# The order in which a mixture-of-experts stage takes its sixteen experts

## The chip, the cores and the metric

The kernel runs on one core of a Trainium2 chip. The metric is the device time of one execution in microseconds (us). The core has five engines that matter here: PE (matrix products), DVE (vector work), ACT (activations and copies), POOL (GpSimd) and SP (SyncE, which here only issues transfers). They run side by side and wait for each other on semaphores; each takes its own instructions strictly in order. Sixteen DMA engines move data for all of them.

## The reference

The program computes one transformer-like layer for 640 tokens (512 latent, 128 context). Everything up to the second normalisation is untouched by this change. What follows is the mixture of experts:

```python
for e in range(N_EXPERTS):                       # 16 experts
    he = jax.nn.silu(t @ w1[e]) * (t @ w3[e])    # t: (tokens, 1024), w1/w3: (1024, 512)
    y = y + combine[:, e:e + 1] * (he @ w2[e])   # w2: (512, 1024), combine is zero but for 2 experts
x = x + gate2 * y
```

Each token has two experts with a weight other than zero. In float32 an expert's three matrices are 2 MB each, 96 MB for the sixteen.

## The kernel before

**Ahead of the stage.** A long first part computes the attention and convolution branches, the output projection and the router. The router's counts give an order of the experts by size: `expert_at(0)` is the largest, `expert_at(15)` the smallest. Normalised tokens are written to `h2_scratch` and the residual rows to `y_scratch`, both in memory outside the core.

**Tiles of the stage.** The experts are taken in eight couples t = 0 to 7. Couple t has a larger expert a (`expert_at(7 - t)`) and a smaller one b (`expert_at(8 + t)`). Of couples 0 to 5 (`WHOLE = 6`) the *main tile* has 128 slots: 96 tokens of a and 32 of b. In couples 6 and 7 the main tile has a's tokens alone, the second largest and the largest expert. Further tokens of b go into a *half tile* of 64 slots; two neighbouring half tiles (t even, t odd) share one down product. So there are eight main and four half outputs, twelve in all, numbered by `out_main(t)` and `out_half(j)`.

**PE.** For a couple: `main_gate(t)` and `main_up(t)` (L2436; for couples 6 and 7 L2438), `half_gate_up(t)` (L2460, L2461), `hidden_T(t)` (L2470), the transposition of the next gathered tokens (`next_tokens`, L2402), `half_hidden_T(t)` (L2478), `main_down(t)` (L2498, for couples 6 and 7 L2500), and after every odd couple `half_down(t // 2)` (L2512). The last two couples are interleaved by hand: `main_down(6)`, the half product of couple 7, parts of the gate product of couple 7, `half_down(3)`, the rest of gate, up, hidden, `main_down(7)`. `weight_table` (L2414) sums the table of slot weights, five steps, of which two stand before the first gate product and three after it. Each down product n may not write its bank until DVE has read product n - 1 (semaphore `y_gated`).

**SP** issues 48 loads of 2 MB (L659 for gate and up, L663 for down), in one fixed order, each behind the semaphore that says its buffer is free. There are six buffers for gate and up weights and three for down weights. What waits on SP holds up all that stands behind it.

**DVE.** `hidden` (L1886) and `hidden_half` (L1894) multiply; `gate_difference` (L1877) prepares the output gate once; `slot_gates(n)` (L1906) fills one of two buffers `gated`, and for n of 2 or more waits until the rows of output n - 2 are added; `rows_made(n)` (L1914) multiplies the two halves of down product n into that buffer.

**POOL** adds the rows of output n to `y_scratch` with indirect, accumulating DMAs (`add_rows`, L872), called *puts* here: two for a couple's main tile (96 rows by `slot_rows_out`, 32 rows by `slot_rows_b`), two for a half output (64 rows by `slot_rows_out`, 64 by `slot_rows_q`), one for a main tile of one expert. Each put waits until the one before has landed. Behind each output it gathers tokens for a later tile (L840).

**The end.** The last output, couple 7's main tile, is not put. When all puts have landed, POOL gathers its 128 rows from `y_scratch` (L913), DVE multiplies and adds (L1945, L1948), and POOL writes them (L851, L853).

Of the kernel before, what the change touches and what calls it, by code (L numbers as in the profile page):

```python
# [222 lines left out]
TOKEN_TILES = [col for t in range(COUPLES) for col in ((t,) if t % 2 else (t, COUPLES + t // 2))]  # L223
XG = 3


def out_main(t):

    return t + t // 2 if t + 1 < COUPLES else TILES - 1


def out_half(j):

    return 3 * j + 2 if j + 1 < QUADS else TILES - 2


def gate_up_units():

    unit = {}
    for t in range(COUPLES):  # L240
        unit[("gate", "a", t)] = unit[("gate", "b", t - 2)] if t >= 2 else 4 * t
        unit[("gate", "b", t)] = unit[("up", "b", t - 2)] if t >= 2 else 4 * t + 1
        unit[("up", "a", t)] = unit[("gate", "a", t - 1)] if t else 2
        unit[("up", "b", t)] = unit[("up", "a", t - 1)] if t else 3
    return unit


def down_units():

    unit = {("a", 0): 0, ("b", 0): 1, ("a", 1): 2, ("b", 1): 0}  # L250
    for t in range(2, COUPLES):
        first, second = (("b", "a") if t + 1 == COUPLES else ("a", "b"))
        unit[(first, t)] = unit[("a", t - 1)] if t % 2 == 0 else unit[("b", t - 2)]
        unit[(second, t)] = unit[("b", t - 2)] if t % 2 == 0 else unit[("a", t - 1)]
    return unit
# [3 lines left out]
GU_LOADS = [(part, which, t) for t in range(COUPLES)  # L259
            for part, which in ((("gate", "b"), ("gate", "a"), ("up", "b"), ("up", "a")) if t + 1 == COUPLES  # L260
                                else (("gate", "a"), ("gate", "b"), ("up", "a"), ("up", "b")))]
DOWN_LOADS = [(which, t) for t in range(COUPLES) for which in ("ba" if t + 1 == COUPLES else "ab")]
# [22 lines left out]
def build(nc, io):  # L285
# [4 lines left out]
    with ExitStack() as ctx:  # L290
# [279 lines left out]
        def _(sp):  # L570
# [100 lines left out]
            for t in range(COUPLES - 1):  # L671
                a, b = expert_at(COUPLES - 1 - t), expert_at(COUPLES + t)
                if t == 1:
                    sp.wait_ge(s_late, 1)
                if t >= 2:
                    sp.wait_ge(s_half_mm, t - 1)
                load_gate_up("gate", "a", t, a)
                if t == 0:
                    job_done(sp, "wo", 2 * NT - 1)
                load_gate_up("gate", "b", t, b)  # L680
                if t:
                    sp.wait_ge(s_gate_mm, t)
                load_gate_up("up", "a", t, a)
                if t:
                    sp.wait_ge(s_up_mm, t)
                else:
                    sp.wait_ge(s_xg[0], 16)
                    sp.wait_ge(s_outx, 16 * NT + 16)
                load_gate_up("up", "b", t, b)
                if t == 0:  # L690
                    sp.wait_ge(s_x2, 2 * NT)
                    sp.wait_ge(s_last_scaled, 1)
                elif t == 1:
                    sp.wait_ge(s_wtable, NT)
                elif t % 2:
                    sp.wait_ge(s_d, 2 * out_half(t // 2 - 1) + 2)
                elif t:
                    sp.wait_ge(s_d, 2 * out_main(t - 1) + 2)
                load_down("a", t, a)
                if t % 2:  # L700
                    sp.wait_ge(s_d, 2 * out_main(t - 1) + 2)
                elif t:
                    sp.wait_ge(s_d, 2 * out_half(t // 2 - 1) + 2)
                load_down("b", t, b)
            t = COUPLES - 1
            a, b = expert_at(0), expert_at(EXPERTS - 1)
            sp.wait_ge(s_half_mm, t - 1)
            load_gate_up("gate", "b", t, b)
            load_gate_up("gate", "a", t, a)
            sp.wait_ge(s_up_mm, t)  # L710
            load_gate_up("up", "b", t, b)
            load_gate_up("up", "a", t, a)
            sp.wait_ge(s_d, 2 * out_half(t // 2 - 1) + 2)
            load_down("b", t, b)
            sp.wait_ge(s_d, 2 * out_main(t - 1) + 2)
            load_down("a", t, a)
# [25 lines left out]
        def _(pool):  # L742
# [161 lines left out]
            for t in range(COUPLES - 1):  # L904
                add_main(t)
                gather_next(XG + 2 + out_main(t))
                if t % 2:
                    add_half(t // 2)
                    gather_next(XG + 2 + out_half(t // 2))
            add_half(QUADS - 1)  # L910
# [32 lines left out]
        def _(act):  # L943
# [241 lines left out]
            def hidden_T(n):  # L1185
                act.wait_ge(s_HT, n + 1)
                if n:
                    act.wait_ge(s_d, 2 * out_main(n - 1) + 2)
# [17 lines left out]
            tokens_T(1, half=True)  # L1206
            for t in range(COUPLES - 2):
                silu_main(t)
                silu_half(t)
                hidden_T(t)  # L1210
                tokens_T(2 + out_main(t))
                half_hidden_T(t)
                if t % 2:
                    tokens_T(2 + out_half(t // 2), half=True)
            t = COUPLES - 2
            silu_main(t)
            silu_half(t)
            hidden_T(t)
            tokens_T(TILES - 1)
            half_hidden_T(t)  # L1220
            silu_half(t + 1)
            half_hidden_T(t + 1)
            silu_main(t + 1)
            hidden_T(t + 1)
# [13 lines left out]
        def _(dve):  # L1238
# [642 lines left out]
            def hidden(t):  # L1881
                dve.wait_ge(s_up_mm, t + 1)
                dve.wait_ge(s_sg, t + 1)
# [761 lines left out]
```

## Time and profile before

| | us |
|---|---|
| median of 3 runs | 1214.71 |
| lowest | 1213.96 |
| the profiled execution's own time | 1214.03 |
| its span, first to last instruction | 1212.2 |
| granted TensorE clock, mean | 0.985 of full speed |
| PE busy | 1162.1 (96%) |
| DVE busy | 537.4 (44%) |
| ACT busy | 226.0 (19%) |
| POOL busy | 321.2 (27%) |
| read from and written to memory | 192.51 MB, 16.29 MB |

Matrix products are pipelined, so PE's busy share says that it rarely stands idle, not how near it is to its peak. The stage of the experts takes about the last 325 of the 1212 us. All times below are counted from the start of the span.

### The profile page before, as it was taken

What the parts mean: (1) busy time and instruction counts of PE and PEld (TensorE: products, weight loads), DVE (VectorE), ACT (ScalarE), POOL (GpSimd) and SP (SyncE); (2) the same over time, 40 slices, a digit from 0 to 9 for tenths busy, and PEclk for the clock granted to TensorE, in tenths of its full rate; (3) what the DMA queues carried; (4) which work ended last, traced back from release to release, by engine and by line L of the source; (5) the groups of instructions that cost most, each with busy time, mean ns of one, the idle gap of its engine ahead of it and who ended that gap; (6) DMA issues with size and microseconds to landing.
All of it is one profiled execution on the core that took longest, in us unless ns stands there. A gap on an engine that the chain in (4) does not pass through costs nothing.

```text
span 1212.2 us, 14456 instructions
## 1 busy us (share of the span) xinstructions
PE 1162.1 (96%) x5750; PEld 711.3 (59%) x5751; DVE 537.4 (44%) x1047; ACT 226.0 (19%) x478; POOL 321.2 (27%) x269
## 2 busy tenths in 40 slices
PE   4999999999999999999999999999988999999994
PEld 1467677677777777777777777755543333333432
DVE  2463369365596675265334433535582211111121
ACT  3212247322473001100110011002111111111000
POOL 0464700277103233233433333100001021121111
PEclk9999999999999999999999999999978999999998
DMA  9844320022200222222112214641169999999974
GB/s 351 310 153 165 126 79 1 18 71 78 79 1 1 70 70 71 70 70 70 70 70 69 70 70 168 227 143 69 70 261 395 411 410 405 396 404 410 403 304 135
DMA packets 52611, 206.48 MB, mean 170 GB/s; under 512 B 3433, under 2 KB 4009, under 8 KB 46352
## 3 DMA queue, kind: packets, MB, share of 16 engines
q1 hardware_dynamic: 47120, 187.82, 40.1%
q0 software_dynamic: 4672, 15.63, 4.7%
q10 hardware_dynamic: 752, 2.11, 0.4%
q8 instruction: 46, 0.75, 0.3%
q14 instruction: 21, 0.17, 0.0%
HBM read 192.51 MB, written 16.29 MB: 172 GB/s over the span
## 4 chain that ended last, share of the span: by engine, by line
PE 90%; DMA 6%; DVE 2%; issue 1%; ACT 0%; POOL 0%; SPq 0%; POOLq 0%; DVEq 0%
PE psum L2260 35%; PE psum L2066 12%; PE psum L2436 6%; PE psum L2324 6%; PE psum L2460 4%; PE psum L2168 4%; PE psum L2044 4%; PE psum L1986 3%; PE psum L2228 3%; PE psum L2498 3%; PE psum L2512 2%; DMA weight_ring<-in_w 2%; PE psum L2438 2%; PE psum L2202 1%; DMA weight_ring<-in_w_ada 1%; PE psum L2402 1%
## 5 line engine op out<-in xcount | busy, mean ns | idle before, releaser
L2260 PE MATMUL psum<-arena,weight_ring 128*128 128x320 f32 x928 | 256.9, 432 | 0.0
L2260 PEld LDWEIGHTS psum<-arena,weight_ring 128*128 128x128 f32 x928 | 175.9, 190 | 72.7
L765 POOL TENSOR_TENSOR weight_ring<-weight_ring 128x512 f32<-128x512 f32 x80 | 105.0, 1313 | 353.8 <-DMA weight_ring<-in_w_in 202.9
L2260 PE MATMUL psum<-x,weight_ring 128*128 128x320 f32 x640 | 179.5, 432 | 0.0
L2260 PEld LDWEIGHTS psum<-x,weight_ring 128*128 128x128 f32 x640 | 121.1, 190 | 49.6
L766 POOL TENSOR_TENSOR weight_ring<-weight_ring 128x512 f32<-128x512 f32 x80 | 111.2, 1390 | 0.0
L1540 DVE TENSOR_TENSOR arena<-psum,arena 128x320 f32<-128x320 f32 x124 | 59.4, 487 | 91.9 <-PE psum L2260 91.2
L2066 PE MATMUL psum<-weight_ring,x 128*128 128x256 f32 x384 | 88.0, 380 | 0.0
L2436 PE MATMUL psum<-weight_ring,arena 128*32 128x512 f32 x512 | 78.7, 609 | 1.1 <-ACT arena L1170 1.1
L2066 PEld LDWEIGHTS psum<-weight_ring,x 128*128 128x128 f32 x384 | 71.7, 190 | 10.7 <-issue 1.1
L2324 PE MATMUL psum<-weight_ring,arena 128*128 128x512 f32 x160 | 71.8, 596 | 0.0
L2066 PE MATMUL psum<-weight_ring,arena 128*128 128x256 f32 x288 | 67.6, 381 | 0.0
L1540 DVE TENSOR_TENSOR arena<-psum,ropeC 128x320 f32<-128x320 f32 x40 | 19.6, 491 | 102.6 <-PE psum L2260 102.5
L1134 ACT ACTIVATE ropeC<-psum 128x320 f32<-128x320 f32 x28 | 12.2, 437 | 263.7 <-PE psum L2260 231.6
L2066 PEld LDWEIGHTS psum<-weight_ring,arena 128*128 128x128 f32 x288 | 53.3, 190 | 10.8 <-issue 4.3
L1090 ACT ACTIVATE arena<-psum,softmax_stats 128x640 f32<-128x640 f32 x64 | 50.5, 792 | 7.4 <-DVE softmax_stats L1465 7.4
L1465 DVE TENSOR_REDUCE softmax_stats<-psum 128x2 f32<-128x1280 f32 x32 | 47.7, 1490 | 6.7 <-PE psum L2168 6.5
L948 ACT ACTIVATE arena<-psum 128x512 f32<-128x512 f32 (+1 forms) x49 | 26.9, 552 | 123.7 <-PE psum L2081 59.7
L872 POOL DMA_INDIRECT y_scratch<-arena,slot_rows_out x11 | 19.1, 1738 | 111.6 <-DVE arena L1914 68.7
L2324 PEld LDWEIGHTS psum<-weight_ring,arena 128*128 128x128 f32 x160 | 29.3, 190 | 31.2 <-issue 31.1
L2044 PE MATMUL psum<-weight_ring,arena 128*64 128x512 f32 x192 | 44.2, 613 | 2.7 <-ACT arena L959 2.7
L2168 PE MATMUL psum<-arena 64*128 64x128 f32 (+3 forms) x256 | 46.3, 467 | 0.0
(348 smaller groups left out, 1471.4 us busy)
## 6 DMA issues: line engine op xcount, KB each, us to landing
arena<-in_w SPq DMA_DIRECT2D x22, 2048.0 KB, 18.4
weight_ring<-in_w SPq DMA_DIRECT2D x21, 2048.0 KB, 25.4
weight_ring<-in_w_in SPq DMA_DIRECT2D x16, 2048.0 KB, 8.4
arena<-in_w_ada SPq DMA_DIRECT2D x6, 2048.0 KB, 11.5
x<-in_w SPq DMA_DIRECT2D x5, 2048.0 KB, 25.5
weight_ring<-in_w_ada SPq DMA_DIRECT2D x8, 1024.0 KB, 14.3
x<-in_x_sample SPq DMA_DIRECT2D x2, 2048.0 KB, 12.2
weight_ring<-in_w_conv_out SPq DMA_DIRECT2D x2, 2048.0 KB, 7.8
```

The lines of the kernel that those rows point to most:

```text
L765: nc.gpsimd.tensor_tensor(out[:, 0:2], a_[:, 0:2], b_[:, 0:2], op)
L766: nc.gpsimd.tensor_tensor(out[:, 2:4], a_[:, 2:4], b_[:, 2:4], op).then_inc(signal, 1)
L1090: last = A(prob[n % 2][:, c, :], S[:, KEYS * c:KEYS * (c + 1)], ACT.Exp, bias=st[:, c:c + 1], accum_out=st[:, 4 + c:5 + c])
L1465: V.reduce_max(sm[:, 8 * (n % 4):8 * (n % 4) + 2], S2, axis=AX, negate=True).then_inc(s_max, 1)
L1540: return V.tensor_tensor(out, product_psum(q, name), value, add)
L2044: last = mm(ps[LANE * half:LANE * (half + 1), 0:512], hT[:, k, HALF * half:HALF * half + LANE], w, start=(k == 0), stop=(k == KT - 1))
L2066: last = mm(ps[:, 0:256], x_[:, k, :], w_[:, k, :], start=(k == 0), stop=(k == 3))
L2168: last = mm(psum[:, base + KEYS * c + lo:base + KEYS * c + hi], q, kT[64 * c:64 * (c + 1), h, key:key + hi - lo], start=True, stop=True)
L2260: last = mm(product_psum(q, name), w[:, k, :], src[:, k, :], start=(k == 0), stop=(k == 3))
L2324: last = mm(ps[:, 0:512], mixT[:, k, P * i:P * (i + 1)], w[:, k, :], start=(k == 0), stop=(k == KT - 1))
L2436: last = mm(out[rows_, :], xgT[:, k, rows_], (b if lane == 3 else a)[:, k, :], start=(k == 0), stop=(k == KT - 1))
L2460: mm(half_psum[gate:gate + LANE, :], tokens, gate_w[:, k, :], start=(k == 0), stop=(k == KT - 1))
```

## The change

The order of the tiles changes; the set of products, loads and rows does not.

- `FIRST` is couple 6, `LAST` couple 7. The main tile of `FIRST` (second largest expert) is now taken ahead of all couples. Its weights are loads 1 to 3.
- Then come the couples 0 to 5. The half tiles of couples 6 and 7 (the two smallest experts) stand between the down products at the end: half product of couple 6, `half_down(2)`, `main_down(5)`, half product of couple 7, three steps of the last gate product, `half_down(3)`, five steps of it, up, down.
- The outputs are numbered by `OUT_TILES`. Which buffer a load goes to, what it waits for, and the order of the 48 loads follow.
- The three small products that shift index rows (L2525 to L2528 of before) stand ahead of `weight_table`.
- At the end DVE multiplies both halves of the last product before it waits for the gathered rows, and only the two additions stand behind the wait.

```diff
-TOKEN_TILES = [col for t in range(COUPLES) for col in ((t,) if t % 2 else (t, COUPLES + t // 2))]
+FIRST, LAST = COUPLES - 2, COUPLES - 1
+MAINS = [FIRST] + list(range(WHOLE)) + [LAST]
+TOKEN_TILES = [FIRST, 0, COUPLES, 1, 2, COUPLES + 1, 3, 4, COUPLES + 2, 5, LAST, COUPLES + 3]
+OUT_TILES = [FIRST, 0, 1, COUPLES, 2, 3, COUPLES + 1, 4, COUPLES + 2, 5, COUPLES + 3, LAST]
...
+            first = expert_at(LAST - FIRST)
+            load_gate_up("gate", "a", FIRST, first)
+            job_done(sp, "wo", 2 * NT - 1)
+            load_gate_up("up", "a", FIRST, first)
+            sp.wait_ge(s_x2, 2 * NT)
+            sp.wait_ge(s_last_scaled, 1)
+            load_down("a", FIRST, first)
...
+            a, b, small = expert_at(0), expert_at(EXPERTS - 1), expert_at(EXPERTS - 2)
+            t = WHOLE - 1
+            sp.wait_ge(s_half_mm, t)
+            load_gate_up("gate", "b", FIRST, small)
+            load_gate_up("up", "b", FIRST, small)
+            sp.wait_ge(s_gate_mm, before(t) + 1)
+            load_gate_up("gate", "b", LAST, b)
+            sp.wait_ge(s_up_mm, before(t) + 1)
+            load_gate_up("up", "b", LAST, b)
+            sp.wait_ge(s_half_mm, t + 1)
+            load_gate_up("gate", "a", LAST, a)
+            load_gate_up("up", "a", LAST, a)
+            sp.wait_ge(s_d, 2 * out_half(t // 2) + 2)
+            load_down("b", FIRST, small)
+            sp.wait_ge(s_d, 2 * out_main(t) + 2)
+            load_down("b", LAST, b)
+            load_down("a", LAST, a)
...
+            for n, tile in enumerate(OUT_TILES[:-1]):
+                if tile < COUPLES:
+                    add_main(tile)
+                else:
+                    add_half(tile - COUPLES)
+                gather_next(XG + 2 + n)
...
+            hidden_half(FIRST)
+            rows_made(out_half(WHOLE // 2 - 1))
+            slot_gates(out_main(WHOLE - 1))
+            rows_made(out_main(WHOLE - 1))
+            hidden_half(LAST)
+            slot_gates(out_half(QUADS - 1))
+            rows_made(out_half(QUADS - 1))
+            slot_gates(TILES - 1)
+            hidden(LAST)
+            rows_made(TILES - 1)
             dve.wait_ge(s_acc, 16)
             for half in range(2):
...
+                dve.wait_ge(s_prod, 2 * TILES - 1 + half)
                 rows_ = acc[:, 512 * half:512 * (half + 1)]
-                last = V.tensor_tensor(rows_, rows_, part, add)
+                last = V.tensor_tensor(rows_, rows_, gated[(TILES - 1) % 2][:, 512 * half:512 * (half + 1)], add)
             last.then_inc(s_y, 1)
...
+            t = WHOLE - 1
+            next_tokens(5 + 3 * (t // 2))
+            half_gate_up(FIRST)
+            half_down(t // 2)
+            half_hidden_T(FIRST)
+            main_down(t)
+            half_gate_up(LAST)
+            pe.wait_ge(s_xgT, TOKEN_TILES.index(LAST) + 1)
+            pe.wait_ge(s_sg, before(LAST))
+            main_part(LAST, "gate", gate_psum, range(0, 2))
+            half_hidden_T(LAST)
+            main_part(LAST, "gate", gate_psum, range(2, 3))
             half_down(QUADS - 1)
```

PE at the start of the stage, before: the first token tile is transposed (L2402), then the gate product of couple 0 in 32 products of 32 rows (L2436), the last three steps of the weight table (L2414), the shifts, the second token tile, and up (the row that ends the piece).

```order
L2402 MATMUL psum<-ident,arena 128x128 [waits tokens_gathered0]
L2436 MATMUL psum<-weight_ring,arena 32x512 [waits weights_loaded0,weights_loaded2,xgT_copied]
L2436 MATMUL psum<-weight_ring,arena 32x512 x31
L2414 MATMUL psum<-arena,ropeS 128x184 [waits weight_rows_ready]
...
L2414 MATMUL psum<-arena 128x184 [waits weight_rows_ready]
...
L2525 MATMUL psum<-ident,rowpack 16x128 [waits late_rowpack_ready]
...
L2402 MATMUL psum<-ident,arena 128x128 [waits tokens_gathered1,xgT_copied]
L2402 MATMUL psum<-ident,arena 128x128 x7
L2436 MATMUL psum<-arena 32x512 [waits gate_up_loaded3,gate_up_loaded2]
```

PE at the same place, of the change (L2466 is the product of a tile of one expert, L2442 the weight table, L2430 the token tile, L2500 the transposition of the hidden rows, L2464 the product of a couple).

```order
L2430 MATMUL psum<-ident,arena 128x128 x7
L2466 MATMUL psum<-weight_ring,arena 128x512 [waits weights_loaded2,xgT_copied]
L2466 MATMUL psum<-weight_ring,arena 128x512 x7
L2442 MATMUL psum<-arena,ropeS 128x184 [waits weight_rows_ready]
...
L2442 MATMUL psum<-arena 128x184 [waits weight_rows_ready]
L2442 MATMUL psum<-arena 128x184
L2466 MATMUL psum<-weight_ring,arena 128x512 [waits weights_loaded0]
L2466 MATMUL psum<-weight_ring,arena 128x512 x7
L2430 MATMUL psum<-ident,arena 128x128 [waits tokens_gathered1,xgT_copied]
L2430 MATMUL psum<-ident,arena 128x128 x7
L2500 MATMUL psum<-ident,arena 128x128 [waits hidden_ready]
L2500 MATMUL psum<-ident,arena 128x128 x3
L2464 MATMUL psum<-arena 32x512 [waits gate_up_loaded2,gate_up_loaded3,silu_done,xgT_copied]
```

The first gate and up products are now of one expert, one load each, and the gate product of couple 0 follows behind the second token tile.

DVE behind the index tables, before: `hidden(0)`, `hidden_half(0)`, `gate_difference`, `slot_gates(0)`, the two halves of the first product.

```order
L1886 SCALAR_TENSOR_TENSOR arena<-psum,ropeC,arena 128x512 [waits silu_done,up_done,slot_weights_ready]
L1894 SCALAR_TENSOR_TENSOR slot_one_hots<-psum,ropeC,ropeS 64x512 [waits half_silu_done]
L1877 TENSOR_TENSOR arena<-arena 128x1024 [waits gate2_rows]
L1906 SCALAR_TENSOR_TENSOR arena<-arena,ropeC 128x1024 [waits dve_steps]
L1914 TENSOR_TENSOR arena<-psum,arena 128x512 [waits down_done,slot_gates_ready]
```

DVE at the same place, of the change (L1914 is `hidden`, L1922 `hidden_half`, L1904 `gate_difference`, L1935 `slot_gates`, L1943 `rows_made`).

```order
L1914 SCALAR_TENSOR_TENSOR arena<-psum,ropeC,arena 128x512 [waits silu_done,up_done,slot_weights_ready]
L1914 SCALAR_TENSOR_TENSOR arena<-psum,ropeC,arena 128x512 [waits hidden_transposed,silu_done,up_done]
L1922 SCALAR_TENSOR_TENSOR slot_one_hots<-psum,ropeC,ropeS 64x512 [waits half_silu_done]
L1904 TENSOR_TENSOR arena<-arena 128x1024 [waits gate2_rows]
L1935 SCALAR_TENSOR_TENSOR arena<-arena,ropeC 128x1024 [waits dve_steps]
L1943 TENSOR_TENSOR arena<-psum,arena 128x512 [waits down_done,slot_gates_ready]
```

The reading of the first down product (output 0, now that of `FIRST`) stands behind the half tile of couple 0, which PE computes later than that down product.

POOL at the end, before: the puts of outputs 7 (rows out, rows b), 8 (a half output: out, q), 9 (one put) and 10 (out, q), then the gather. The row with x2 is output 9's only put and the first of output 10.

```order
L872 DMA y_scratch<-arena,slot_rows_out 768x1024 [waits rows_added,y_gated]
L872 DMA y_scratch<-arena,slot_rows_b 768x1024 [waits rows_added,y_gated]
L872 DMA y_scratch<-arena,slot_rows_out 768x1024 [waits rows_added,y_gated]
L872 DMA y_scratch<-arena,slot_rows_q 768x1024 [waits rows_added,y_gated]
L872 DMA y_scratch<-arena,slot_rows_out 768x1024 [waits rows_added,y_gated] x2
L872 DMA y_scratch<-arena,slot_rows_q 768x1024 [waits rows_added,y_gated]
L913 DMA x<-y_scratch,slot_rows_out 128x1024 [waits rows_added]
```

POOL at the end, of the change: outputs 8 (half: out, q), 9 (couple 5's main tile: out, b), 10 (half: out, q), then the gather.

```order
L900 DMA y_scratch<-arena,slot_rows_out 768x1024 [waits rows_added,y_gated]
L900 DMA y_scratch<-arena,slot_rows_q 768x1024 [waits rows_added,y_gated]
L900 DMA y_scratch<-arena,slot_rows_out 768x1024 [waits rows_added,y_gated]
L900 DMA y_scratch<-arena,slot_rows_b 768x1024 [waits rows_added,y_gated]
L900 DMA y_scratch<-arena,slot_rows_out 768x1024 [waits rows_added,y_gated]
L900 DMA y_scratch<-arena,slot_rows_q 768x1024 [waits rows_added,y_gated]
L940 DMA x<-y_scratch,slot_rows_out 128x1024 [waits rows_added]
```

Output 9 has two puts in place of one, and the two half products come on PE within about three down products of each other.

## Rows read from the trace of the kernel before

**Rows 1.** Stretches: us; PE, PEld, DVE, ACT, POOL busy; clock, DMA share, GB/s.
```profile
940.00:1060.00 120.00, 120.00 (x914) 42.62 (x914) 22.02 (x26) 13.78 (x21) 18.08 (x13) 1.00 1.02 407
1110.00:1160.00 50.00, 50.00 (x230) 21.00 (x228) 8.53 (x11) 6.59 (x10) 6.23 (x4) 1.00 1.02 408
1160.00:1180.00 20.00, 20.00 (x81) 7.16 (x78) 4.07 (x6) 0.97 (x2) 1.57 (x1) 1.00 0.77 286
```

**Rows 2.** PE's longest waits from 900 on: total, times, longest.
```profile
PE psum L2436 <- DMA weight_ring<-in_w: 2.9, 1, 2.9
PE psum L2414 <- DVE arena L1782: 2.8, 2, 2.3
```

**Rows 3.** The chain that ended last, its end: start, us, what.
```profile
1171.88 7.04 PE psum L2512 x32
...
1180.40 5.07 DMA y_scratch<-arena,slot_rows_out
...
1186.28 4.58 DMA y_scratch<-arena,slot_rows_q
1191.12 11.10 DMA x<-y_scratch,slot_rows_out
1202.30 0.70 DVE arena L1945
...
1207.30 1.00 POOL y_prompt L853
```

**Rows 4.** PE's timeline, the last product: start, us, engine, line, shape.
```profile
1190.82 7.13 PE L2500 MATMUL psum<-arena 128*128 128x512 f32 x16 [0.69 <-ACT arena L1189]
```

**Rows 5.** POOL's timeline, puts of outputs 7 to 9.
```profile
1122.78 1.74 POOL L872 DMA_INDIRECT y_scratch<-arena,slot_rows_out  x1 [14.55 <-DVE arena L1914]
1134.93 1.32 POOL L872 DMA_INDIRECT y_scratch<-arena,slot_rows_b  x1 [10.41 <-DMA y_scratch<-arena,slot_rows_out]
1142.90 1.77 POOL L872 DMA_INDIRECT y_scratch<-arena,slot_rows_out  x1 [6.65 <-DMA y_scratch<-arena,slot_rows_b]
1154.07 1.41 POOL L872 DMA_INDIRECT y_scratch<-arena,slot_rows_q  x1 [9.40 <-DMA y_scratch<-arena,slot_rows_out]
1164.24 1.57 POOL L872 DMA_INDIRECT y_scratch<-arena,slot_rows_out  x1 [8.76 <-DMA y_scratch<-arena,slot_rows_q]
```

**Rows 6.** PE's timeline, the first gate product and the second token tile.
```profile
915.27 8.98 PE L2436 MATMUL psum<-weight_ring,arena 128*32 128x512 f32 x64 [1.11 <-ACT arena L1170]
...
927.49 1.16 PE L2402 MATMUL psum<-ident,arena 128*128 128x128 f32 x8
```

**Rows 7.** The chain again, couple 1 from gate to half down product.
```profile
951.86 13.73 PE psum L2436 x128
...
972.62 0.68 PE psum L2470 x4
...
981.81 1.09 PE psum L2402 x8
...
989.92 13.87 PE psum L2436 x128
```

**Rows 8.** DVE's timeline, around the first reading of a down product.
```profile
950.49 1.23 DVE L1877 TENSOR_TENSOR arena<-arena 128x1024 f32<-128x1024 f32 x1 [6.40 <-DMA arena<-rows_scratch]
951.75 1.28 DVE L1906 SCALAR_TENSOR_TENSOR arena<-arena,ropeC 128x1024 f32<-128x1024 f32 x1
953.07 1.29 DVE L1914 TENSOR_TENSOR arena<-psum,arena 128x512 f32<-128x512 f32 x2
```

**Rows 9.** The chain, couple 5's up product behind its one wait.
```profile
1097.95 7.07 PE psum L2436 x64
```

**Rows 10.** SP's timeline, loads 4 and 48, and the landing of load 48.
```profile
912.15 0.33 SPq L659 DMA_DIRECT2D x<-in_w  x1
...
1159.59 0.33 SPq L663 DMA_DIRECT2D arena<-in_w  x1
...
DMA to landing us min/median/max: 17.9/17.9/17.9
```

More of the change, by code:

```diff
@@ L232, in out_half @@
 def out_half(j):
-    return 3 * j + 2 if j + 1 < QUADS else TILES - 2
+    return OUT_TILES.index(COUPLES + j)
 def gate_up_units():
[L239 to L244, printed above, removed]
+    unit = {("gate", "a", FIRST): 0, ("up", "a", FIRST): 1, ("gate", "a", 0): 2, ("gate", "b", 0): 3, ("up", "a", 0): 4, ("up", "b", 0): 5}
@@ new lines, in gate_up_units @@
+    unit[("gate", "b", -1)], unit[("up", "b", -1)] = 0, 1
+    for t in range(1, WHOLE):
+        unit[("gate", "a", t)], unit[("gate", "b", t)] = unit[("gate", "b", t - 2)], unit[("up", "b", t - 2)]
+        unit[("up", "a", t)], unit[("up", "b", t)] = unit[("gate", "a", t - 1)], unit[("up", "a", t - 1)]
+    t = WHOLE - 1
+    unit[("gate", "b", FIRST)], unit[("up", "b", FIRST)] = unit[("gate", "b", t - 1)], unit[("up", "b", t - 1)]
+    unit[("gate", "b", LAST)], unit[("up", "b", LAST)] = unit[("gate", "a", t)], unit[("up", "a", t)]
@@ L245, in gate_up_units @@
+    unit[("gate", "a", LAST)], unit[("up", "a", LAST)] = unit[("gate", "b", t)], unit[("up", "b", t)]
     return unit
 def down_units():
[L250 to L254, printed above, removed]
+    unit = {("a", FIRST): 0, ("a", 0): 1, ("b", 0): 2, ("a", 1): 0, ("b", 1): 1}
@@ L255, in down_units @@
+    for t in range(2, WHOLE):
+        unit[("a", t)] = unit[("a", t - 1)] if t % 2 == 0 else unit[("b", t - 2)]
+        unit[("b", t)] = unit[("b", t - 2)] if t % 2 == 0 else unit[("a", t - 1)]
+    t = WHOLE - 1
+    unit[("b", FIRST)], unit[("b", LAST)], unit[("a", LAST)] = unit[("b", t - 1)], unit[("b", t)], unit[("a", t)]
     return unit
 GU_UNIT, DOWN_UNIT = gate_up_units(), down_units()
-GU_LOADS = [(part, which, t) for t in range(COUPLES)
-            for part, which in ((("gate", "b"), ("gate", "a"), ("up", "b"), ("up", "a")) if t + 1 == COUPLES
-                                else (("gate", "a"), ("gate", "b"), ("up", "a"), ("up", "b")))]
@@ L262 @@
-DOWN_LOADS = [(which, t) for t in range(COUPLES) for which in ("ba" if t + 1 == COUPLES else "ab")]
+GU_LOADS = ([("gate", "a", FIRST), ("up", "a", FIRST)]
+            + [(part, which, t) for t in range(WHOLE) for part in ("gate", "up") for which in "ab"]
+            + [(part, which, t) for which, t in (("b", FIRST), ("b", LAST), ("a", LAST)) for part in ("gate", "up")])
+DOWN_LOADS = [("a", FIRST)] + [(which, t) for t in range(WHOLE) for which in "ab"] + [("b", FIRST), ("b", LAST), ("a", LAST)]
@@ L670, in _ @@
             sp.wait_ge(s_order, 1)
[L671 to L675, printed above, removed]
+            first = expert_at(LAST - FIRST)
[5 more added lines that the diff above has]
+            load_down("a", FIRST, first)
+            for t in range(WHOLE):
+                a, b = expert_at(LAST - t), expert_at(COUPLES + t)
+                if t == 0:
+                    sp.wait_ge(s_xg[0], 16)
+                elif t == 1:
+                    sp.wait_ge(s_gate_mm, before(FIRST) + 1)
+                else:
                     sp.wait_ge(s_half_mm, t - 1)
@@ L704, in _ @@
                 load_down("b", t, b)
[L705 to L715, printed above, removed]
@@ L1901, in _, with slot_gates @@
                 adds_before[out_half(j)] = 2
-            def slot_gates(n, tile):
+            def slot_gates(n):
+                tile = OUT_TILES[n]
                 if n >= 2:
```

202 lines of the change are left out of this document (89 added, 113 removed).

## The prediction

> **What bounds the kernel now.** I read the stretches first. From 940 to 1160 us PE is busy all the time at full clock, and the DMA engines are too, at 407 and 408 GB/s [rows 1]. Both are near their limit together, so next come PE's waits: from 900 on, PE waits for weights once, 2.9 us, and for the weight table 2.8 us [rows 2]. PE therefore sets the pace up to the last half product, and the weights keep just ahead of it. Then the chain that ended last: PE's `half_down(3)` (1171.88 to 1178.92), two puts at 1180.40 and 1186.28, the gather of 11.10 us, the last additions from 1202.30 [rows 3]. PE's own last product ends at 1190.82 + 7.1 = 1197.9 [rows 4], 4.4 us before the gathered rows arrive. So the last 23 us belong to the puts and the gather, and PE's ordinary end is hidden. What has to be asked of this change is when the last puts can start and how many stand in line.
>
> A put's price is read from one issue to the next on POOL, since each waits for the one before. While weights stream: 96 rows 1134.93 - 1122.78 = 12.2 us, 32 rows 8.0, 64 rows (out) 11.2, 64 rows (q) 10.2 [rows 5]. With the weight queue empty: 64 rows (out) 1186.28 - 1180.40 = 5.9, 64 rows (q) 4.8 [rows 3].
>
> **PE's start.** All weights and matrix work are the same in amount; only the order is new. PE starts as before with the gathered tokens at 915.27. Gate of `FIRST` takes the 9.0 us that couple 0's gate takes [rows 6], as it has the same product work (32 quarter-width products against 8 full ones) and the same start, when PE still runs slower than later; until 924.3. The one difference ahead of it is that SP's third load is issued some 3 us later than before, with the tokens' rows still to be written behind two loads in place of three; I count nothing for it. The weight table ends at 927.1, a little ahead of the second token tile at 927.49 [rows 6], since the shifts now stand earlier. A gate or an up product costs 7.0 us at full clock: 128 in 13.73 to 13.87 [rows 7]. From there: up of `FIRST` to 934.1, tokens 1.1 and the copy behind them (gate may start 1.1 us after the transposition, as at 915.27, with the hidden transposition inside) to 936.4, gate of couple 0 to 943.4, down of `FIRST` (7.0) to 950.4, tokens 0.9, up of couple 0 to 958.3, half products 7.0 to 965.3, three transpositions 2.2 (972.62 to 974.8) to 967.5.
>
> **A new wait.** Here `main_down(0)` wants the bank that holds `FIRST`'s product, whose reading stands on DVE behind the half tile of couple 0. The silu of the half tile is done at 965.9, DVE's multiplication 0.75 later, then 1.23 + 1.28 + 0.65 for gate difference, gates and first half of the product [rows 8]: 969.9. PE waits about 2.4 us, and everything queued behind that product with it. The landing of the gate rows (DVE waited for it until 950.49 [rows 8]) is early enough. `main_down(0)` ends at 977.0, and couple 1 starts there, where it started at 951.86 [rows 7]: 25.1 us later. That is 21.0 for the moved tile's three products, 2.4 of wait and 1.7 of small steps.
>
> **Where PE stands at the end.** Couple 5's up product began at 1097.95 after the 2.9 us wait [rows 2, 9], so couple 5 began at 1088.0. Now it begins at 1088.0 + 25.1 = 1113.1. Then gate and up 14.0, half 7.0, transpositions 2.2, tokens 1.1, a copy of 1.3 that the half product of `FIRST` must wait for (before, a down product covered it), that half product 7.0, `half_down(2)` 7.0: 39.6, so `half_down(2)` ends at 1152.7. The transposition, `main_down(5)`, the half product of couple 7, three gate steps (0.87 each) with a transposition and `half_down(3)` take 0.6 + 7.0 + 7.0 + 3.5 + 7.0 = 25.1, to 1177.8.
>
> **The weights.** 45 loads from 912.15 to 1159.59 + 17.9 = 1177.5 are 5.9 us each, puts and gathers included [rows 10]. SP takes its waits in order; the place where the new order starves the queue is the second down load of couple 2 (load 21), which waits for `half_down(0)`, 38.1 us (951.86 to 989.92 [rows 7]) after couple 1's start: 1015.1. Loads 4 to 20 need 17 x 5.9 = 100.3 us, so they are in by 1012.5 and the queue stands empty about 2.6 us. From then it stays behind PE: 28 loads make 1015.1 + 165.2 = 1180.3 for the last. Load 41 (up weights of the second smallest expert) lands at 1015.1 + 21 x 5.9 = 1139.0 and is wanted at 1113.1 + 25.6 = 1138.7: no cover, each us of delay there is one of the whole. Load 47 (down weights of the smallest) lands at 1174.5 and is wanted at 1170.8, which puts `half_down(3)`'s end at 1181.5. Up then ends 4.3 + 7.0 later at 1192.8, and hidden, transposition, copy and last down product (9.1) at 1201.9.
>
> **The puts.** Output 8 (a half output) can be put 1.5 us after its product (1180.40 against 1178.92 [rows 3]): 1154.2. Six puts follow one another: 11.2 + 10.2 loaded, to 1175.6. The pair of couple 5's main tile starts there. The weights still stream for 5 us, so its 96 rows cost between 5.9 and 12.2; I take 9.0. Its 32 rows have no unloaded row: at most the loaded 8.0, and as lower bound I set 4.0, a little under the unloaded 64 rows' 4.8; with most weights in by then I take 5.3. That gives 1189.9. The half output 10, ready on DVE by 1183, stands in line for 7 us; its pair costs 5.9 + 4.8, to 1200.6. Gather 11.1: 1211.7. `slot_gates(11)` waits for output 9's puts (1189) and only `hidden(LAST)` is behind it, wanted at 1192.8: hidden.
>
> **The end and the sum.** Only two additions of 0.7 remain behind the gather, where before two multiplications and two additions stood: 1213.1, a gain of 1.4. From the last addition to the end of the span it was 1212.2 - 1205.1 = 7.1: 1220.2. The profiled execution's own time is 1.8 above its span: 1222. Against its own 1214.0 that is 8 us, 0.7% more; the median of the runs shown is 0.7 above that execution, which is inside my range.
>
> In short: the earlier tile and the hidden multiplications gain, the single put of output 9 has become a pair, and six puts stand where the last two stood nearly free.
>
> **A rule against the rows.** An unloaded put of 64 rows of 4 KB costs 4.8 to 5.9 us from issue to issue [rows 3], a loaded one 10.2 to 11.2 [rows 5]. By the Trainium skill, page "DMA: Bandwidth & Descriptors", section "Anatomy of one DMA", a DMA from GpSimd takes about 2.0 us plus its bytes over 436 GB/s, so 2.6 us for this put. By that rule six puts need some 20 us with their issue gaps, they keep up with PE, and the sum would be that of the first rival. The rows say twice to four times as much, and the sum goes by them.
>
> **Rivals.**
> 1. *PE sets the end, the puts keep up.* If the six puts cost no more than the unloaded ones (5.9 and 4.8, some 32 us) even while weights stream, output 10 is put as soon as it is made: 1177.8 to 1181.5 + 1.5 + 10.7 + 11.1 = 1201.1 to 1204.8 at the gather's end, PE's last product read by 1202.6 or earlier. Then 1.4 + 7.1 + 1.8: 1211 to 1215. For it: the queue has idle moments and fewer other puts in the last 30 us. Against it: [rows 1] show 408 GB/s, and the loaded puts of [rows 5] lie at just that place. 15%.
> 2. *Weights come late, slower by over 2%.* Load 41 has no slack. At 6.2 us a load it lands 6 us later, `half_down(2)` ends at 1159, the weights end at 1189, and couple 5's pair costs its loaded 12.2 + 8.0: about 1234. To pass 1239 (2%) the loads would have to take 6.5 us or more, or the queue would have to stand empty for some 10 us more than I found. For it: SP now waits for outputs that come 25 us later. Against it: nine buffers are full when PE begins, and the rate of [rows 10] already has the puts in it. 12% for 1228 to 1239, 4% beyond.
> 3. *The change only moves the same end about.* PE's idle time in the stage is a few us in all [rows 2], so nothing in the order can gain more than those and the 1.4 at the end: about 1209. 2%.
>
> **How the numbers follow.** My forecast, the line of puts sets the end, has 67%; its own range is 1214 to 1230: the pair of output 9 at its lower bounds (5.9 + 4.0, 4.4 less) with the half puts 2 us lighter each, and at its upper ones (12.2 + 8.0, 5.9 more) with 2 us of delay at load 41. With the rivals at both sides 1212 to 1231 holds 8 in 10. Two per cent (24 us) is about what a measurement of this kernel can tell from no change: faster by over 2% 1%, slower by over 2% 4%, within 95%.
>
> **What would show it.** Right: couple 1's gate near 977 and a PE wait of 2 to 3 us on DVE's L1943 just before its down product; `half_down(2)` ending near 1153; the last seven indirect DMAs of POOL without a wait for DVE between them from 1154 on, the gather issued near 1200; last weights landing near 1180. Wrong: POOL waiting for L1943 before output 10 (puts keep up), a gather that is issued before 1194, or PE waiting more than 4 us for weights ahead of the half product of `FIRST`.

## The result, and the profile after

The changed kernel takes 1225.8 us (median of 1222.4, 1225.5, 1226.0 and 1227.0), the kernel before beside it 1214.2 us (1214.0, 1214.2 and 1214.7; a fourth execution took 2465.7 us and is left out): 1.009 times as long, 95% interval 1.0065 to 1.0115. The profiled execution of the changed kernel is its fastest, 1222.4 us with a span of 1220.6.

PE's longest waits from 900 us on, where before there were two [rows 2]:

```profile
PE psum L2490 <- DMA x<-in_w: 3.6, 1, 3.6
PE psum L2528 <- DVE arena L1943: 2.5, 1, 2.5
```

The second is the wait that the new order makes ahead of couple 0's down product. The chain that ended last (start, us, what) shows the rest; [rows 3, 7] are its rows of before:

```profile
977.09 13.73 PE psum L2464 x128
...
1116.45 25.03 DMA x<-in_w
1150.74 6.90 PE psum L2542 x31
1159.12 9.17 DMA y_scratch<-arena,slot_rows_out
1169.12 9.35 DMA y_scratch<-arena,slot_rows_q
1179.30 5.61 DMA y_scratch<-arena,slot_rows_out
1185.75 3.49 DMA y_scratch<-arena,slot_rows_b
1190.06 5.21 DMA y_scratch<-arena,slot_rows_out
1196.09 4.69 DMA y_scratch<-arena,slot_rows_q
1201.05 11.07 DMA x<-y_scratch,slot_rows_out
```

Couple 1 starts at 977.09. Load 41, issued at 1116.45, lands at 1141.5; then `half_down(2)`, and from 1159 to the end nothing but puts and the gather. PE's timeline around that load (start, us, engine, line, shape, count, idle before):

```profile
1113.20 13.92 PE L2464 MATMUL psum<-weight_ring,arena 128*32 128x512 f32 x128
...
1141.62 1.09 PE L2490 MATMUL psum<-arena 128*64 128x512 f32 x1 [3.63 <-DMA x<-in_w]
...
1149.70 0.59 PE L2490 MATMUL psum<-arena 128*64 128x512 f32 x1
...
1150.56 7.05 PE L2542 MATMUL psum<-arena 128*64 128x512 f32 x32
1157.54 0.69 PE L2508 MATMUL psum<-ident,slot_one_hots 64*128 64x64 f32 x4
```

A product of the same shape takes 1.09 us behind the wait and 0.59 at the end of the stretch. The stretches (columns as in [rows 1]) give the reason, the granted clock:

```profile
1141.60:1145.80 4.20, 4.18 (x10) 1.36 (x12) 0.00 (x0) 0.00 (x0) 0.00 (x0) 0.50 1.01 433
1145.80:1150.50 4.70, 4.70 (x24) 1.70 (x22) 0.00 (x0) 0.00 (x0) 0.00 (x0) 1.00 1.00 429
```

For 4.2 us PE ran at 0.50, that is 1.2 GHz, after it had been idle for 3.6 us. The Trainium skill, page "TensorE: Matmul & The Clock Gate", section "Part 1: The HAM clock gate", says that the gate has two levels, half and full, and falls back to half when PE idles; the trace agrees for this wait.

The line of puts in POOL's timeline:

```profile
1159.12 1.72 POOL L900 DMA_INDIRECT y_scratch<-arena,slot_rows_out  x1 [25.81 <-DVE arena L1943]
1169.12 1.41 POOL L900 DMA_INDIRECT y_scratch<-arena,slot_rows_q  x1 [8.27 <-DMA y_scratch<-arena,slot_rows_out]
1179.30 1.77 POOL L900 DMA_INDIRECT y_scratch<-arena,slot_rows_out  x1 [8.78 <-DMA y_scratch<-arena,slot_rows_q]
1185.75 1.32 POOL L900 DMA_INDIRECT y_scratch<-arena,slot_rows_b  x1 [4.68 <-DMA y_scratch<-arena,slot_rows_out]
1190.06 1.78 POOL L900 DMA_INDIRECT y_scratch<-arena,slot_rows_out  x1 [2.99 <-DMA y_scratch<-arena,slot_rows_b]
1196.09 1.41 POOL L900 DMA_INDIRECT y_scratch<-arena,slot_rows_q  x1 [4.25 <-DMA y_scratch<-arena,slot_rows_out]
1201.05 1.00 POOL L940 DMA_INDIRECT x<-y_scratch,slot_rows_out  x1 [3.55 <-DMA y_scratch<-arena,slot_rows_q]
```

Only the first put waits for DVE; each of the others waits for the one ahead, output 10's too (1190.06), though its product ended at 1182.8. In the kernel before, output 10's first put waited for its product and not for a put:

```profile
1180.40 1.73 POOL L872 DMA_INDIRECT y_scratch<-arena,slot_rows_out  x1 [14.59 <-DVE arena L1914]
```

### The profile page after: what moved, and what is told of

Same layout as the page of the kernel before. It is cut to its first block, busy times and chain, and to the rows that moved or that the text cites. A ratio compares the mean times of both kernels' runs of the same rounds, so it can differ in the third digit from the quotient of the medians.

```text
span 1220.6 us, 14457 instructions
## 1 busy us (share of the span) xinstructions
PE 1161.5 (95%) x5750; PEld 713.0 (58%) x5751; DVE 538.9 (44%) x1047; ACT 226.4 (19%) x478; POOL 323.6 (27%) x269
## 4 chain that ended last, share of the span: by engine, by line
PE 85%; DMA 7%; DVE 2%; issue 1%; ACT 0%; SPq 0%; POOL 0%; POOLq 0%; DVEq 0%
PE psum L2288 35%; PE psum L2094 12%; PE psum L2464 6%; PE psum L2352 5%; PE psum L2196 4%; PE psum L2490 4%; PE psum L2256 3%; PE psum L2528 3%; PE psum L2072 3%; DMA x<-in_w 2%; PE psum L2014 2%; PE psum L2542 2%; DMA y_scratch<-arena,slot_rows_out 2%; PE psum L2466 1%; PE psum L2230 1%; DMA y_scratch<-arena,slot_rows_q 1%
## 5 line engine op out<-in xcount | busy, mean ns | idle before, releaser
L2464 PE MATMUL psum<-weight_ring,arena 128*32 128x512 f32 x512 | 76.7, 592 | 0.0
L2094 PEld LDWEIGHTS psum<-weight_ring,arena 128*128 128x128 f32 x288 | 53.3, 190 | 10.8 <-issue 4.3
```

What stands on the lines that cost most here:

```text
L2094: last = mm(ps[:, 0:256], x_[:, k, :], w_[:, k, :], start=(k == 0), stop=(k == 3))
L2464: last = mm(out[rows_, :], xgT[:, k, rows_], (b if lane == 3 else a)[:, k, :], start=(k == 0), stop=(k == KT - 1))
```

## Experiments

The runs below were made on three chips (e1 to e3 with the repeated changed kernel; e4 to e7; e8 to e10), each beside the kernel before, which took 1216.2 to 1216.5 us on them. "Less" is against the repeated changed kernel, 1225.6 us. Its eight executions, four with the result and four here, lie between 1222.4 and 1227.1, so the size of such a difference is good to one or two us.

### The changed kernel again

No edit.

> The changed kernel as it is, on the chip of the runs beside it, so that they can be compared with it. All theories: the span and the chain of the first profile, that is PE waiting 3.6 us for load 41 ahead of the half product of FIRST, output 8 put at 1159.1, six puts in line, gather issued at 1201.1, span 1220.6 us, median near 1225.8.

1225.6 us, ratio 1.0076 (1.0055 to 1.0096), span 1223.3. The chain is the same. Its wait for load 41 is longer this time:

```profile
PE psum L2490 <- DMA x<-in_w: 4.8, 1, 4.8
```

So this wait differs from execution to execution (3.6 to 4.8 us in the runs that kept it), and with it the time. From output 8's put to the gather's issue it is 1203.43 - 1160.36 = 43.1 us (41.9 in the first profile). That interval is what I compare, as the parts ahead differ by some us between executions.

### One put fewer (e1), two puts fewer (e2)

```
-                    add_rows(n, 96, P, idx_b[0:32, t:t + 1])
+                    if t + 1 < WHOLE:
+                        add_rows(n, 96, P, idx_b[0:32, t:t + 1])
```

with the counts `ADDS` and `adds_before` one less; in the second kernel the whole `add_main(5)` is left out, with counts two less. The rows that are not put are missing in the result of both.

> Couple 5's 32 rows of the second expert are not put (their part is missing in the output); everything else is the changed kernel. Theory (the line of puts sets the end): that put stood 4.3 us in the line (issued 1185.75, the next one 1190.06), and output 10's product was long ready (half_down(3) ends at 1182.8, so 1184.3), so the gather is issued 4.3 us earlier, near 1196.7, and the span is 4.3 us less, 1216.3. Rival 1 (PE sets the end): 0, span 1220.6, since PE's last down product still ends at 1203.6. Rival 2 (weights set it): 0 as well.

1220.7 us, ratio 1.0033 (1.002 to 1.0046): 4.9 less than the changed kernel, where 4.3 was expected. Output 8's put to the gather takes 1199.23 - 1160.79 = 38.4 us, 4.6 less. PE's order and amount of work are the same in both, so PE doesn't set the end.

> Neither put of output 9 (couple 5's main tile) is made; its rows are missing in the output. Theory (line of puts): the two stood 10.8 us in the line, but output 10 can't be put before 1182.8 + 1.5 = 1184.3, where it was put at 1190.1; so 5.8 us less and not 10.8, and POOL's wait ahead of output 10 changes from the put before to DVE's L1943: gather issued at 1195.3, span near 1214.8. PE's last product (1203.6) is still done ahead of the gathered rows (1206.4). Rival 1 (PE sets the end): 0. If puts were cheaper without their neighbours the gain could not grow, since half_down(3) bounds it.

1218.4 us, ratio 1.0021 (1.0011 to 1.003): 7.1 less (5.8 expected). POOL's timeline shows where the line ends:

```profile
1172.68 1.41 POOL L900 DMA_INDIRECT y_scratch<-arena,slot_rows_q  x1 [7.73 <-DMA y_scratch<-arena,slot_rows_out]
1188.54 1.72 POOL L900 DMA_INDIRECT y_scratch<-arena,slot_rows_out  x1 [14.45 <-DVE arena L1944]
```

Output 10 now waits 14.5 us for its own product. Two puts that cost some 11 us in the line are worth 7, since `half_down(3)` stands behind them as the next bound.

### Load 41 ahead of load 39 (e3)

```
-                load_down("b", t, b)
+                if t + 1 < WHOLE:
+                    load_down("b", t, b)
...
             load_gate_up("gate", "b", FIRST, small)
             load_gate_up("up", "b", FIRST, small)
+            sp.wait_ge(s_d, 2 * out_main(t - 1) + 2)
+            load_down("b", t, b_last)
```

> Only SP's order is changed: the gate and up weights of FIRST's smaller expert (loads 40 and 41) are issued ahead of couple 5's second down weights (load 39) in place of behind it. Load 41 landed at 1141.5, PE had waited 3.6 us for it and then ran at the lower clock for 4.2 us, which cost about another 2.1 us (steps of 0.86 us in place of 0.43). Theory (load 41's lateness starts the last line, and the line of puts carries it to the end): load 41 lands about 6 us earlier, near 1135.5, PE waits no more ahead of the half product and keeps its full clock, half_down(2) ends near 1152 in place of 1157.6, output 8 is put near 1153.5. If the puts cost what they did, the span is 5.6 us less (1215.0); if they cost up to 1 us more each while the weights still stream, 2 to 3 us less. Rival 1 (PE alone sets the end) says 5.6 less as well, with the gather issued after PE's last product. Rival 2 (the rate of the weights sets the end, the order doesn't matter): 0, with the wait moved to couple 5's down product or to load 47.

1220.2 us, ratio 1.0041 (1.0026 to 1.0055): 5.3 less, near the upper of the two sizes expected. SP issues loads 40 and 41 at 1103.8 and 1104.2, some 12 us earlier. The wait for a load is gone ahead of the half product; what stands there is the copy of 1.1 us that the prediction had counted. Waits and POOL's timeline:

```profile
PE psum L2495 <- ACT arena L1202: 1.1, 1, 1.1
```

```profile
1155.67 1.72 POOL L905 DMA_INDIRECT y_scratch<-arena,slot_rows_out  x1 [23.11 <-DVE arena L1948]
...
1198.88 1.00 POOL L945 DMA_INDIRECT x<-y_scratch,slot_rows_out  x1 [3.47 <-DMA y_scratch<-arena,slot_rows_q]
```

The line starts 4.7 us earlier and is as long as before (43.2). The place of two loads in the queue was 5 us of the whole; the rival by which only the rate counts falls. One part of the expectation missed: PE did not keep its full clock. The half product took 8.6 us (1138.51 to 1147.12), behind the copy alone.

### FIRST's product is read first (e4)

```
             hidden(FIRST)
-            hidden(0)
-            hidden_half(0)
             gate_difference()
             slot_gates(0)
             rows_made(0)
+            hidden(0)
+            hidden_half(0)
             slot_gates(1)
```

> Only DVE's order is changed, from the changed kernel: gate difference, the gates and the reading of FIRST's product stand ahead of couple 0's hidden multiplication in place of behind its half tile. Theory as predicted: PE's wait of 2.5 us for DVE's L1943 ahead of couple 0's down product goes, couple 1 starts 2.5 us earlier (near 974.4), SP's load 21 too, since the weight queue is almost empty there (217 to 238 GB/s between 1014 and 1018 in place of some 400), so load 41 comes 2.5 us earlier as well and the whole is 2.5 us less, about 1223. Rival 2 (the weights' rate sets it, the queue is not really empty at load 21): PE's wait for load 41 grows from 3.6 to about 6 us, and the whole stays as it was.

1221.9 us, ratio 1.0047 (1.0032 to 1.0062): 3.7 less, where 2.5 was expected; the interval just overlaps that of the repeated changed kernel (1.0055 to 1.0096), so the size is loose. The wait for L1943 is gone, output 8 is put at 1157.80 in place of 1160.36, and load 41 also comes earlier, so the queue did have room at loads 20 and 21. The wait for it stays:

```profile
PE psum L2490 <- DMA x<-in_w: 4.5, 1, 4.5
```

### Both waits removed (e10)

The two edits above together.

> e3 and e4 together on the changed kernel: both waits that the new order brought to PE (3.6 us for load 41, 2.5 us for the reading of FIRST's product) are removed, the order of the tiles and outputs stays. Theory: the two add up, since both stand ahead of the first put of the last line: 5.3 (e3) and 3.6 (e4) less 1 us that e4 owed to the same wait for load 41; about 7.5 less than 1225.6, so 1218. The rest to the kernel before (1216.5) is then the line of six puts. Rival 2 (rate of the weights): as e3, 1220, with a new wait of 2 us for weights.

1216.3 us, ratio 1.0002 (0.9992 to 1.0012): the whole loss is gone, 9.3 us. I had expected 7.5. Output 8 is put at 1152.09, 8.3 us earlier than in the repeated profile of the changed kernel, and the line has 1195.03 - 1152.09 = 42.9 us. The half product runs at full clock this time (1136.62 to 1143.53, 6.9 us), where it took 8.6 in e3.

With PE earlier, load 47 comes too late (PE's timeline):

```profile
1172.54 8.78 PE L2547 MATMUL psum<-arena 128*64 128x512 f32 x32 [3.73 <-DMA arena<-in_w]
```

So rival 2 is right that a wait for weights appears, and wrong that it costs: `half_down(3)` ends at 1181.3, output 10 could be put at 1182.8, and the put ahead of it holds it until 1184.21. The order of the tiles and the six puts are still those of the change. Against the kernel before with the better tail alone (e6 below, 1214.6) some 2 us remain; the other 9 of the 11 us are the two waits and what they brought with them.

### Hardly any weights beside the puts (e9)

```
+                few = slice(0, 1 if t == LAST else KT)
-                sp.dma_start(gu_unit[unit], up_src(io["w1"] if part == "gate" else io["w3"], e)).then_inc(s_gu[unit], 16)
+                sp.dma_start(gu_unit[unit][:, few, :], up_src(io["w1"] if part == "gate" else io["w3"], e)[:, few, :]).then_inc(s_gu[unit], 16)
```

and the same for the last three down loads (a quarter of each). The products then use what lay in the buffers, so the result is not the reference's.

> From the changed kernel: the last seven loads (42 to 48) carry only the first of their eight (gate, up) or four (down) slices, so that hardly any weights stream behind load 41; the products then use what lay in the buffers, and the output is not the reference's. Nothing else differs. Theory (the weights that stream beside a put are what makes it cost 9 to 10 us): output 8's two puts cost the 5.9 and 4.9 that output 10's cost with the queue empty, in place of 10.0 and 10.2, output 9's pair 6.5 and 4.3; the line is empty by 1181, output 10 is put when half_down(3) and DVE are done (1182.8 + 1.5 = 1184.3, POOL waiting for L1943), the gather issued near 1195, the span 6 us less than its neighbours, median about 1219.5 where the changed kernel has 1225.6. By the Trainium skill, page 'DMA: Bandwidth & Descriptors', section 'Anatomy of one DMA' (about 2.0 us plus bytes over 436 GB/s from GpSimd), a put of 64 rows would cost the same 2.6 us with and without other traffic. Rival (a put has its price from itself, not from its neighbours): 10 us each as before, no change of the time.

1218.8 us, ratio 1.0026 (1.0014 to 1.0038): about 6.7 less. POOL's timeline:

```profile
1160.43 1.72 POOL L902 DMA_INDIRECT y_scratch<-arena,slot_rows_out  x1 [26.64 <-DVE arena L1945]
1166.37 1.41 POOL L902 DMA_INDIRECT y_scratch<-arena,slot_rows_q  x1 [4.22 <-DMA y_scratch<-arena,slot_rows_out]
1174.18 1.42 POOL L902 DMA_INDIRECT y_scratch<-arena,slot_rows_out  x1 [6.41 <-DMA y_scratch<-arena,slot_rows_q]
1180.21 1.32 POOL L902 DMA_INDIRECT y_scratch<-arena,slot_rows_b  x1 [4.60 <-DMA y_scratch<-arena,slot_rows_out]
1185.68 1.71 POOL L902 DMA_INDIRECT y_scratch<-arena,slot_rows_out  x1 [4.15 <-DVE arena L1945]
```

Output 8's first put costs 5.9 us where it cost 10.9 in the repeated profile (1160.36 to 1171.22), and output 10 waits for its product again. The second costs 7.8, not 4.9; two of the small loads were issued beside it. So a put is dear because weights stream beside it. The estimate of 2.6 us by the rule of the Trainium skill, page "DMA: Bandwidth & Descriptors", section "Anatomy of one DMA", is met in neither state.

### Couple 5's down product earlier (e5, e7)

```
+            main_down(t)
             half_gate_up(FIRST)
             half_down(t // 2)
             half_hidden_T(FIRST)
-            main_down(t)
             half_gate_up(LAST)
```

with outputs 8 and 9 exchanged in `OUT_TILES` and on DVE, and SP's wait between the last down loads gone.

> From the changed kernel: couple 5's down product stands ahead of FIRST's half product in place of behind it and half_down(2), as in the kernel before (outputs 8 and 9 change places; SP issues the last three loads together behind half_down(2)). It takes the place of PE's wait for load 41 (3.6 to 4.8 us) and of the slow steps behind it (2.1 us), and exposes one copy of 1.3 us ahead of LAST's half product. Theory: the put of couple 5's 96 rows starts near 1147, 13 us earlier than output 8 was put, but loaded: 12.2 + 8.0, then output 9 (half) 10 + 8, output 10 put near 1185 in place of 1192.5, 11 us more to the gather at 1196: span about 7 us less than its neighbours' 1223.3, median near 1218.5. Rival 1 (PE sets the end): PE's end comes some 4 us earlier, so 4 less. Rival 2 (weights): load 48 still lands near 1178 to 1181, so 0 to 1 less.

1220.1 us, ratio 1.0029 (1.0016 to 1.0042): 5.5 less, where 7 was expected. The down product covers load 41, but then load 47 is late, with the lower clock behind it again (PE's timeline):

```profile
1176.00 9.68 PE L2541 MATMUL psum<-arena 128*64 128x512 f32 x32 [4.66 <-DMA arena<-in_w]
```

This product takes 7.09 us at full clock (e8 below). Output 10 is put at 1187.18 and waits for its product; I had it at 1185, held by the line.

> e5 and e4 together, the version that may reach the kernel before. Theory: without the 2.5 us wait everything from couple 1 on is 2.5 us earlier than in e5, load 41 too, and couple 5's down product still covers it: about 1216. Rival 2 (weights' rate): as e5, about 1218.5, with waits for weights in the last 60 us.

With the reading first as well: 1216.3 us, ratio 1.0004 (0.9994 to 1.0015), as expected; no difference from the kernel before.

### Load 45 behind load 47 (e8)

```
             load_gate_up("gate", "a", LAST, a)
-            load_gate_up("up", "a", LAST, a)
...
             load_down("b", LAST, b)
+            load_gate_up("up", "a", LAST, a)
```

> From e7: the up weights of the largest expert (load 45) are issued behind the two down loads that half_down(3) needs, in place of ahead of them. In e7 PE waited 4.9 us for load 47 and then ran at the lower clock (9.88 us for half_down(3) in place of 7.1). Now load 47 lands some 5 us earlier, that wait and the slow steps go, and PE is 7.7 us earlier from half_down(3) on. Theory (line of puts): no more than 1 us less all the same, since in e7 the put ahead of output 10 landed at about the moment at which output 10 was ready (issued 1173.6, the next one 1182.5); the wait in front of output 10 changes from DVE's L1943 to the put before. Rival 1 (PE sets the end): up to 7.7 us less, median near 1209.

1214.8 us, ratio 0.999 (0.9979 to 1.0), 1.5 less than e7, whose interval overlaps: no difference is shown. PE's timeline, and POOL's:

```profile
1167.34 7.09 PE L2541 MATMUL psum<-arena 128*64 128x512 f32 x32 [1.50 <-DMA arena<-in_w]
```

```profile
1173.41 1.40 POOL L899 DMA_INDIRECT y_scratch<-arena,slot_rows_q  x1 [9.20 <-DMA y_scratch<-arena,slot_rows_out]
1181.35 1.78 POOL L899 DMA_INDIRECT y_scratch<-arena,slot_rows_out  x1 [6.53 <-DMA y_scratch<-arena,slot_rows_q]
```

`half_down(3)` ends at 1174.4 where it ended at 1181.0 in e7, and output 10's put moves by 1.1 us only (1182.49 to 1181.35), since it waits for the put ahead. Rival 1, which had PE set the end and 7.7 us to gain, falls in this order of work too.

### The tail alone, on the kernel before (e6)

```
-            dve.wait_ge(s_gate, n + 1)
+            rows_made(n)
             dve.wait_ge(s_acc, 16)
```

and only the two additions left in the loop behind it.

> The kernel before with only one part of the change: the last product's two multiplications by the gates stand ahead of the wait for the gathered rows, the two additions alone behind it. Theory: behind the gather stood two multiplications and two additions (1202.3 to 1205.1, 2.8 us); PE's last product ends 4.4 us ahead of the gathered rows, so both multiplications are hidden: 1.4 us less, ratio 0.9988. Rival: nothing, if PE's end were what the last stretch waits for.

1214.6 us against 1216.5, ratio 0.9983 (0.9974 to 0.9991): 1.8 less, 1.4 expected. This part of the change is a gain, and alone it makes the one kernel here that is faster than the one before beyond its interval (by 0.2%).

## Why the prediction came out as it did

1222 us were predicted, 1225.8 measured, inside the range of 1212 to 1231 and within 2%, as given 95%. The line of puts set the end, as predicted, but two terms were mis-sized in opposite directions, and a cost of the clock was in no term.

- **PE's start and the new wait.** Couple 1 at 977.0 predicted, 977.1 measured; the wait 2.4 and 2.5 us. Couple 5 at 1113.1 and 1113.2. Inside that, the gate product of `FIRST` took 10.0 us in place of 9.0 and began 0.5 earlier. The wait taken away alone (e4) gave 3.7. Five of the seven profiles that have this wait show the product behind it 1.7 us longer, at the lower clock (last section), and no term had that.
- **The weights, mis-sized.** Load 41 was to land at 1139.0; it landed at 1141.5. The rate was right. The step that failed is the one that had loads 4 to 20 in by 1012.5 and the queue empty when load 21 was issued. SP held load 20 back until couple 1's down product was done. SP's wait ahead of load 20 in the changed kernel (L2528 is `main_down`), its timeline (loads 20 and 21), and the landing of load 20:

```profile
SPq L675 <- PE psum L2528: 15.8, 1, 15.8
1007.10 8.42 SPq L675 DMA_DIRECT2D arena<-in_w  x2
DMA to landing us min/median/max: 10.8/10.8/10.8
```

  Load 20 landed at 1017.9, and from there (1141.5 - 1017.9) / 21 = 5.9 us a load, as predicted. Load 41 was predicted 0.3 us after it is wanted, and the sum left even that out. The half product began at 1141.6 in place of 1138.7, and took 8.9 us (1141.62 to 1150.56) in place of 7.0, since PE fell to 1.2 GHz. That slow stretch was in no term. Together `half_down(2)` ended at 1157.6 in place of 1152.7, 4.9 us late. The 3.7 us wait for load 47 did not come, as PE was late itself (the load landed at 1173.1, wanted at 1175.8); in e10, where PE is on time, it comes, and is 3.7 us. Rival 2 thus held in kind, for a few us; its 6 us of delay did not come. The prediction's own sign of being wrong, more than 4 us of PE's wait at this place, stayed away in the first profile (3.6) and is there in the repeated one (4.8), with the line of puts setting the end all the same.
- **The puts, mis-sized the other way.** Predicted 11.2 + 10.2 + 9.0 + 5.3 + 5.9 + 4.8 = 46.4, measured 10.0 + 10.2 + 6.5 + 4.3 + 6.0 + 5.0 = 41.9. Most of it is output 9's pair, 10.8 in place of 14.3. It began at 1179.3, just as the last weights landed (1179.2), where the prediction had it begin 4.7 us before. But its lateness explains little: in e10 it began at 1172.8, 4.3 us before the last weights (1177.1), and cost 7.0 + 4.4 = 11.4. The two values chosen between bounds were some 3 us too high as they stood. That 4.9 late and 4.5 short cancel is therefore luck: the gather was issued at 1201.05, predicted 1200.6.
- **The line of puts sets the end: shown** by e1 (a put of 4.3 us is worth 4.9), e2, e8 and e9. Rival 1 stays a bound not far behind: with two puts fewer, `half_down(3)` limits.
- **The rule against the rows.** Of the 64-row puts, those with the queue empty landed after 5.2 and 4.7 us, the loaded ones after 9.2 and 9.4. The Trainium skill, page "DMA: Bandwidth & Descriptors", section "Anatomy of one DMA", gives an estimate of 2.6 us for this size (2.0 us plus its bytes over 436 GB/s); the trace disagrees in both states, and the measurement decides.
- **The tail.** 1.4 predicted, 1.8 measured alone (interval about 1.1 to 3.2).
- **Rival 3** gave no more than 1209 as the best that the order could do; nothing measured here comes near it: e8 has the fewest waits of PE, and its line of six puts, unbroken from 1141.7 on, keeps it at 1214.8.
- **What is left between 1222 and 1225.8.** The profiled execution took 1222.4, as the sum has it; the others were longer by 3 to 5 us. The repeated profile had 1.2 us more at load 41 and 1.1 more in the line of puts. That these make up the whole of the spread is not shown. A sum made against one execution should have carried this.

## What to carry to other kernels

A load that lands just when it is wanted costs more than its lateness, because an engine whose clock falls behind an idle stretch pays a second time; look first for such loads in a new order, and move them ahead of a load that stands in the queue only to wait for its buffer. A chain of transfers that wait for one another has no fixed price: count how many stand behind the last product that can't start earlier, and price each by what streams beside it. A sum that comes out near is no proof of its terms: compare each one with the trace, as two that are off by 4.9 and 4.5 us can cancel.

## What the hardware showed that I had not expected

The length of a wait of PE did not tell which clock followed. The wait ahead of couple 0's down product is 2.5 us in seven profiles. In the two of the changed kernel the product behind it takes 7.07 us, in those of e1, e2, e3, e5 and e9 8.77. PE's timelines of the changed kernel and of e3, and a stretch of e3:

```profile
970.02 7.07 PE L2528 MATMUL psum<-arena 128*32 128x512 f32 x64 [2.54 <-DVE arena L1943]
967.73 8.77 PE L2533 MATMUL psum<-arena 128*32 128x512 f32 x64 [2.54 <-DVE arena L1948]
```

```profile
968.50:971.40 2.90, 2.90 (x19) 0.81 (x13) 0.87 (x1) 0.00 (x0) 1.98 (x2) 0.50 0.99 424
```

Ahead of `FIRST`'s half product e3 and e10 both idle 1.1 us for a copy. Behind it the clock was 0.50 in e3 and 1.00 in e10 (stretches, e3 first):

```profile
1140.00:1142.00 2.00, 2.00 (x8) 0.70 (x6) 0.00 (x0) 0.00 (x0) 0.00 (x0) 0.50 1.03 442
1136.60:1140.00 3.40, 3.38 (x16) 1.20 (x18) 0.00 (x0) 0.00 (x0) 0.00 (x0) 1.00 1.03 412
```

The kernel before ran on at full clock behind its 2.9 us [rows 2], 7.07 us for the up product [rows 9]; with the tail alone, at the same place behind 3.2 us, the granted clock was 0.50:

```profile
1100.00:1104.00 4.00, 4.00 (x24) 1.12 (x20) 0.00 (x0) 0.00 (x0) 0.00 (x0) 0.50 1.05 370
```

Behind 3.6 us it was 0.50 for 4.2 us, and behind 4.7 us a product of 7.09 us took 9.68. The lower clock added 1.7 us in e3's first case, 1.9 behind the 3.6 us and 2.6 behind the 4.7 us. What decides behind the shorter waits stays open; it wasn't tried. A prediction for one execution should carry a slow stretch behind every wait of PE as a chance.
